# Both heads' probability transposes in one group for two query tiles, and scores ahead of outputs

### What is the reference?

```python
s = q @ k.T * scale + bias          # masked to the keys up to the tile
p = softmax(s, axis=-1)
out = p @ v
```

### What does the change do?

In the pairs' TensorE stream the scores of a query tile come ahead of the value transposes and of the outputs of two tiles earlier. For the query tiles 0 and 1 the transposes of both heads stand in one group, each head in its own half of `pt`, and ScalarE copies both with one instruction; the projection pieces that stood between the two heads' transposes stand behind the group. Tiles 2 and 3 keep a group and a copy for each head. An unused argument goes.

```diff
@@ -349,7 +349,7 @@
                 norm(r)
                 gemm(layer, first + 2, count - 2, KD, src, base=base)
 
-            def softmax_pair(pair, scores_of, guest, shares, values=None, src=vstage, rope=None, ready=0):
+            def softmax_pair(pair, scores_of, guest, shares, values=None, src=vstage, ready=0):
 
                 unit0 = pair * 8
 
@@ -360,6 +360,16 @@
                         last = nc.tensor.transpose(pt[:, kb * P:(kb + 1) * P], probs[:, u % 2, kb * P:(kb + 1) * P],
                                                    c["ident"])
                     last.then_inc(S("soft_t", 2), 1)
+
+                def both_transposes(qt):
+
+                    pe.wait_ge(S("soft_tcopy", 1), unit0 + (2 * qt + 1))
+                    for hh in range(2):
+                        pe.wait_ge(S("soft_p"), unit0 + (2 * qt + hh + 1))
+                        for kb in range(qt + 1):
+                            at = (2 * hh + kb) * P
+                            last = nc.tensor.transpose(pt[:, at:at + P], probs[:, hh, kb * P:(kb + 1) * P], c["ident"])
+                    last.then_inc(S("soft_t", 2), 2)
 
                 def outputs(qt):
 
@@ -388,21 +398,23 @@
                     at += n
 
                 for qt in range(TT + 2):
+                    if qt < TT:
+                        pe.wait_ge(S("soft_exp", 2), unit0 + (2 * qt + 2))
+                        scores_of(qt)
                     if qt == 1 and values is not None:
                         pe.wait_ge(S("soft_ofree", 1), pair + 1)
                         transpose_values("soft", pair, po, src)
                     if qt > 1:
                         outputs(qt - 2)
-                    if qt < TT:
-                        pe.wait_ge(S("soft_exp", 2), unit0 + (2 * qt + 2))
-                        scores_of(qt)
-                    if 0 < qt <= TT:
+                    if qt in (1, 2):
+                        both_transposes(qt - 1)
+                    elif 0 < qt <= TT:
                         transposes(2 * qt - 2)
                     if qt <= TT:
                         dense(shares[qt][0])
-                    if rope:
-                        rope(qt)
-                    if 0 < qt <= TT:
+                    if qt in (1, 2):
+                        dense(shares[qt][1])
+                    elif 0 < qt <= TT:
                         transposes(2 * qt - 1)
                         dense(shares[qt][1])
 
@@ -813,9 +825,18 @@
                     act.wait_ge(S("soft_pv", 1), pair * 4 + (u // 2 + 1))
                     nc.scalar.copy(probs_t[:, u % 2, 0:kw], pt[:, 0:kw]).then_inc(S("soft_tcopy", 1), 1)
 
+                def copy_both(qt):
+                    kw = (qt + 1) * P
+                    act.wait_ge(S("soft_t", 2), unit0 + (2 * qt + 4))
+                    act.wait_ge(S("soft_pv", 1), pair * 4 + (qt + 1))
+                    nc.scalar.copy(probs_t[:, :, 0:kw], pt[:, :].rearrange("p (h k) -> p h k", h=2)[:, :, 0:kw]
+                                   ).then_inc(S("soft_tcopy", 1), 2)
+
                 for qt in range(TT + 1):
+                    if qt in (1, 2):
+                        copy_both(qt - 1)
                     for hh in range(2):
-                        if qt:
+                        if qt > 2:
                             copy_t(2 * qt - 2 + hh)
                         if qt < TT:
                             expo(2 * qt + hh)
```

### Where does the old version spend its time?

How to read it: one execution, slowest core, us unless ns; L and a number is a source line. 1 busy time by engine, 2 the same in 40 slices (tenths; PEclk the granted TensorE clock), 3 DMA queues, 4 the chain that set the end, 5 groups by cost and what they waited for, 6 DMA issues and landing times.

```text
span 2382.8 us, 35317 instructions
## 1 busy us (share of the span) xinstructions
PE 2336.5 (98%) x11510; PEld 1849.0 (78%) x11510; DVE 1098.9 (46%) x1880; ACT 865.1 (36%) x1357; POOL 1186.2 (50%) x1568
## 2 busy tenths in 40 slices
PE   8999999999999999999999999999999999999997
PEld 6776777677888888877678888888877688888885
DVE  5467665443323214526764344354346655242434
ACT  4355344454322223423333222245323243222254
POOL 5345554335564454544335646466533246555564
PEclk9999999999999999999999999999999999999998
DMA  4221112124232232243313323223333222323222
GB/s 159 89 89 50 50 45 67 54 63 133 88 115 89 96 106 82 96 137 98 111 51 100 106 85 104 93 78 107 106 115 98 80 89 97 106 88 106 84 93 89
DMA packets 67000, 219.93 MB, mean 92 GB/s; under 512 B 8128, under 2 KB 8512, under 8 KB 66896
## 3 DMA queue, kind: packets, MB, share of 16 engines
q1 hardware_dynamic: 57168, 196.21, 24.9%
q10 hardware_dynamic: 9728, 22.33, 3.0%
HBM read 212.18 MB, written 2.13 MB: 90 GB/s over the span
## 4 chain that ended last, share of the span: by engine, by line
issue 46%; POOL 39%; PE 9%; POOLq 2%; DVE 2%; ACT 1%; DMA 0%; DVEq 0%; ACTq 0%; SPq 0%
POOL w_lo L1854 38%; PE acc L284 2%; PE acc L286 2%; PE acc L285 2%; POOLq L1887 2%; PE sc L427 0%; PE pt L360 0%; PE po L378 0%; DMA x<-in_x 0%; DVE x L1827 0%; POOL qcur L1884 0%; ACT w_hi L734 0%; POOL kcur L1884 0%; POOLq L1851 0%; POOLq L1860 0%
## 5 line engine op out<-in xcount | busy, mean ns | idle before, releaser
L1854 POOL TENSOR_TENSOR w_lo<-raw,w_hi 128x256 fp32r<-128x256 f32 x1502 | 1138.6, 791 | 1167.5 <-ACT w_hi L734 1165.9
L284 PE MATMUL acc<-act_hi,w_hi 128*128 128x512 f32 x1768 | 706.9, 400 | 14.7 <-DVE act_lo L1222 10.5
L286 PE MATMUL acc<-act_hi,w_lo 128*128 128x512 f32 x1768 | 691.1, 391 | 0.0
L285 PE MATMUL acc<-act_lo,w_hi 128*128 128x512 f32 x1768 | 690.4, 390 | 0.0
L734 ACT CAST w_hi<-raw 128x1024 fp32r<-128x1024 f32 (+1 forms) x390 | 392.6, 1017 | 377.8 <-PE acc L286 221.2
L284 PE MATMUL acc<-y_hi,w_hi 128*128 128x512 f32 x1108 | 442.2, 399 | 0.9 <-POOL w_lo L1854 0.9
L286 PE MATMUL acc<-y_hi,w_lo 128*128 128x512 f32 x1108 | 433.4, 391 | 0.0
L285 PE MATMUL acc<-y_lo,w_hi 128*128 128x512 f32 x1108 | 432.8, 391 | 0.0
L284 PEld LDWEIGHTS acc<-act_hi,w_hi 128*128 128x128 f32 x1768 | 333.4, 189 | 92.5 <-issue 15.0
L286 PEld LDWEIGHTS acc<-act_hi,w_lo 128*128 128x128 f32 x1768 | 332.9, 188 | 71.2
L285 PEld LDWEIGHTS acc<-act_lo,w_hi 128*128 128x128 f32 x1768 | 333.4, 189 | 66.6 <-issue 1.9
(11 more groups left out here) (311 smaller groups left out, 2042.3 us busy)
## 6 DMA issues: line engine op xcount, KB each, us to landing
raw<-in_w_ffn_wide SPq DMA_DIRECT2D x120, 512.0 KB, 3.2
raw<-in_w_in SPq DMA_DIRECT2D x104, 512.0 KB, 3.3
raw<-in_w_rest SPq DMA_DIRECT2D x72, 512.0 KB, 3.2
raw<-in_w_gate SPq DMA_DIRECT2D x24, 512.0 KB, 3.3
raw<-in_w_ple_gate SPq DMA_DIRECT2D x16, 512.0 KB, 3.3
raw<-in_w_branch SPq DMA_DIRECT2D x24, 256.0 KB, 2.7
raw<-in_w_ffn_narrow SPq DMA_DIRECT2D x16, 384.0 KB, 3.0
swap<-wab ACTq DMA_DIRECT2D x64, 64.0 KB, 2.1
```

The source lines that it names most:

```text
L284: nc.tensor.matmul(dst, w[0], src[0], start=start, stop=False)
L285: nc.tensor.matmul(dst, w[0], src[1], start=False, stop=False)
L286: return nc.tensor.matmul(dst, w[1], src[0], start=False, stop=stop)
L1854: last = nc.gpsimd.tensor_tensor(w_lo[:, slot, cut], raw[:, slot % 2, cut], w_hi[:, slot, cut], ALU.subtract)
```

### How fast was the old version?

| what | us |
|---|---|
| median of 3 runs (2381.81 to 2384.67) | 2384.47 |
| the profiled execution's own time | 2384.71 |
| its span | 2382.8 |
| TensorE matmuls busy (98% of the span) | 2336.5 |
| GpSimd busy (50%) | 1186.2 |
| VectorE busy (46%) | 1098.9 |
| ScalarE busy (36%) | 865.1 |
| probability transposes (x320) | 59.0 |
| copies of transposed probabilities on ScalarE (x128) | 54.5 |
| one projection matmul to the next, start to start, in a pair | 0.23 |
| last projection matmul to first output matmul, start to start, in a pair | 0.32 |

### Did it help?

New time over old: 0.998, so close to no change.

The changed kernel took 2378.37 us (median of 13 runs, 2377.35 to 2384.78); the kernel before, run beside it, 2382.80 us (13 runs, 2381.81 to 2387.13). The ratio is 0.998, with a 95% interval of 0.9973 to 0.9988: faster by 0.1 to 0.3%, 4.4 us between the medians. The forecast was 2384.0 us with a range of 2379.8 to 2387.5.

What follows compares the result with a forecast made beforehand. The prediction took TensorE to bound the kernel, busy for 2336.5 of 2382.8 us. Its sum was 2384.5 less 0 to 2, plus 0 to 1.5: 2384.0 us, 8 times in 10 between 2379.8 and 2387.5 us.

Steps and rivals of the forecast that it cites:

- the first one: TensorE, busy 2336.5 of 2382.8 us: the change pays only by what it takes from TensorE's stream, or by opening a wait.
- The start of the sum: The whole kernel's time before the change, taken as 2384.5 us, to which the forecast's gains and losses were applied.
- The second transpose saves nothing on TensorE, as the cost is linear.: Projection stream: one transpose costs 0.11 us, two cost 0.22 us, so one group instead of two saves about nothing.
- The copies saved and the earlier scores lie off the path.: ScalarE, 36% busy, loses 32 copies and scores stand 0.4 to 0.6 us earlier; neither was said to shorten the path.
- 0 to 2: The sum's allowance for time saved in the whole kernel, in us, subtracted from 2384.5 us.
- The swap of scores and outputs only moves a loss of 0.09 us.: TensorE's pairs: the 0.09 us the first small matmul loses behind a projection matmul moves from one to the other.
- 0 to 0.5 us lost where the second head is normalised late.: Attention pairs: both heads' probabilities needed before the first of seven projection pieces; 0 to 0.5 us for a late pair or two.
- The way to the slower side: VectorE late by about 0.5 us in each of twelve pairs with value transposes: TensorE loses about 6 us, time 2390 us.

### Why was the prediction wrong?

The kernel became 4.4 us faster (2382.80 to 2378.37 us), where 0.5 us was forecast. The step that failed is the first one: that only what the change takes from TensorE's own instructions, or a wait that it opens, can change the time. The sum had no term for TensorE's clock, and the clock is the main cause, with about 2.5 of the 4.4 us. In the recurrence stage, behind the first attention, it fell to 1.2 GHz twice in the profiled run of the kernel before and not in that of the changed one, at 2.76 us for a fall (37.16 against 34.40 us for the same head pair). The mean clocks of other runs point the same way: 50 of 56 runs of the kernel before had 0.995 or less, and 3 of 13 of the changed one. The other 1.9 us are put down to TensorE's time in the attentions; the traces show 1.15 us of it in one pair.

The start of the sum was off as well. It began at 2384.47 us, the median of three runs, where 13 runs have 2382.80 us; this is 1.7 of the 5.6 us between forecast and result.

- *The second transpose saves nothing on TensorE, as the cost is linear.* It held: two transposes in one group cost 0.22 us after the change, twice the 0.11 us of a lone one.
- *The copies saved and the earlier scores lie off the path.* This step failed too, for the copies. The prediction had the one row that spoke against it, TensorE's wait of 2.0 us for a copy, and gave it no term by name; that the sum allowed "0 to 2" less, for no stated reason, covers the size by luck. The wait is the end of a chain: in the last pair of the first attention VectorE also prepares the recurrence stage and has almost no gap. There the second head's exponential of tile 1 stood behind the second head's copy of tile 0. With the copies in one, this exponential comes 0.9 us earlier in the pair, VectorE's later work 0.6 to 1.15 us earlier, and the pair takes 32.54 us instead of 33.69. With the transposes and copies grouped but the old order of scores and outputs it took 32.07 us, and the kernel 2378.56 us; with the new order alone the wait stayed at 2.0 us and the kernel took 2382.57 us. The earlier scores were off the path, as said.
- *The swap of scores and outputs only moves a loss of 0.09 us.* Nearly: with it alone three pairs of the latent attention took 88.45 us against 87.82, 0.2 us more for a pair.
- *0 to 0.5 us lost where the second head is normalised late.* It held: one wait of 0.4 us, in the last pair of the second layer. The way to the slower side, 6 us of such waits, did not come.
- *No term for the clock.* The profiled kernel before ran two head pairs at a granted share of 0.91, and that was not read, as the change does not act there. That the change can reach there was shown by delay alone: with the changed kernel held back by 1.36 us ahead of the attention, the median was 2382.19 us, with nine of 12 runs at a mean clock of 0.995 or less; held back by 3.4 us it was 2381.97 us, hardly more than the delay. That the falls need the idle stretches of TensorE was shown by filling them in the kernel before: 2380.17 us, with dummy work.

What the shorter attention changes in that stage is the time at which the same idle stretches come. "Earlier is better" is not the rule: with the kernel before moved 1.36 us earlier, by matmuls left out, the clock was no higher (0.993 to 0.994) and the time 2382.51 us. The eight traces, one of each kernel, sort by another measure. At the start of each, projection matmuls follow each other after 0.43 us, as they also do at a granted clock of 0.50, and from 20.4 to 23.1 us into the span on after 0.23 us: the clock has risen. From this rise to the start of the recurrence stage, to about 0.2 us:

| kernel | from the rise, us | falls in the stage |
|---|---|---|
| changed, with the old order of scores and outputs | 187.1 | 0 |
| changed | 188.1 | 0 |
| before, moved earlier by matmuls left out | 188.7 | 1 |
| before | 189.0 | 2 |
| before, idle stretches filled | 189.2 | 0 |
| before, with the new order of scores and outputs | 189.4 | 2 |
| changed, 1.36 us delay | 189.5 | 2 |
| changed, 3.4 us delay | 190.4 | 0 |

The falls lie between 188.7 and 189.5 us, and there only the filled kernel has none. Counted from the span's start there is no such order: with the new order alone the stage starts at 212.46 us and has two falls, with the delay of 3.4 us at 212.53 us and has none. Kernels with the same order of scores and outputs stand on both sides, so the order itself is not the reason. What stays open is why the falls lie there, and that it is so in each run: single traces do not show that.

The Trainium skill (TensorE: Matmul & The Clock Gate, section "What's actually happening") says that the clock gate watches how busy TensorE is, in a free-running way that a kernel's start does not reset. The traces agree in that the rise comes at 20.4 to 23.1 us and not at one place, and single runs of the changed kernel spread from 2377.35 to 2384.78 us. That a fixed delay of 1.36 us moved the median by 3.8 us shows more of a tie to the kernel's start than that sentence would lead one to expect, and here the measurement decides.

### What carries over to other kernels?

A short wait of the engine that bounds the kernel is followed back to what made it late, through every engine that works in order; a small instruction in front of another one, 18 us earlier, can be half of its cause. Before changes of a few microseconds are compared, the granted clock of each run is read beside its time, and times of one kernel are compared at the same clock; a change can win or lose some microseconds in a stage that it doesn't touch. The mean clock of a run doesn't say where it fell: with the transposes grouped and the old order kept, one run at 0.994 took 2378.56 us, and one run of the changed kernel at 0.994 took 2382.44 us. Where the clock falls behind short idle stretches, filling them with matmuls whose results are overwritten can pay.

### What was not expected of the hardware?

Behind idle stretches of TensorE no longer than 1.35 and 1.64 us, among small matmuls, its clock fell from 2.4 to 1.2 GHz for some microseconds (the next whole 4 us at 0.50); in the changed kernel's trace it did not behind the same stretches (1.37 and 1.65 us). It fell behind the 2.0 us wait at the end of the first attention too, in the kernel with matmuls left out: 1.95 of 4 us were busy, and the next 4 us had a mean clock of 0.70. The Trainium skill (the same page, section "HAM oscillation — how this bites in real kernels") says that waits between bursts of matmuls let the engine fall to its lower clock again and again; the traces agree, with two falls in the recurrence stage of the kernel before and none there once its waits were filled.
